# Transposing stick-breaking weights in whole 128-row blocks instead of two 64-row halves

### What does this kernel compute?

```python
def stick_breaking(q, k, v):
    S = q.shape[1]
    scale = SB_DH ** -0.5
    outs = []
    for blk in range(S // SB_BLOCK):          # 128 queries
        t0 = blk * SB_BLOCK
        t1 = t0 + SB_BLOCK
        z = jnp.einsum('bthd,bshd->bhts', q[:, t0:t1], k[:, :t1]) * scale
        valid = jnp.arange(t1)[None, :] < (t0 + jnp.arange(SB_BLOCK))[:, None]
        log_1m = jnp.where(valid, -jax.nn.softplus(z), 0.0)
        log_stick = lax.cumsum(log_1m, axis=3, reverse=True) - log_1m
        a = jnp.where(valid, jnp.exp(jax.nn.log_sigmoid(z) + log_stick), 0.0)
        outs.append(jnp.einsum('bhts,bshd->bthd', a, v[:, :t1]))
    return jnp.concatenate(outs, axis=1)
```

### Which lines change?

A block of 128 queries by 128 keys of one head was transposed in two instructions, one for each half of 64 query partitions; the halves' results went to two PSUM banks (`r`). Now one instruction transposes the block with all 128 partitions, and the two banks hold the two heads (`h`). So `aT` holds a block's 128 queries side by side, and the product with the values reads them in one run instead of two of 64. The transposes of a unit report once instead of twice.

```diff
@@ weights_transposed
-                for n in range(2 * (b1 - b0)):
-                    h, b = divmod(n, b1 - b0)
-                    for r in range(2):
-                        part = slice(64 * r, 64 * r + 64)
-                        last = nc.tensor.transpose(px[:, r, 64 * n:64 * n + 64], sg[part, U % 2, h, b * P:(b + 1) * P], id_f[part, part])
-                        if n == 2 * (b1 - b0) - 1:
-                            last.then_inc(at_tr, 1)
+                for h in range(2):
+                    for b in range(b1 - b0):
+                        last = nc.tensor.transpose(px[:, h, b * P:(b + 1) * P], sg[:, U % 2, h, b * P:(b + 1) * P], id_f[:, :])
+                last.then_inc(at_tr, 1)
@@ times_v
-                        last = nc.tensor.matmul(px[half, 2, 0:P].rearrange("p (r q) -> p r q", r=2), vs[:, g, b, sub, half],
-                                                aT[:, :, 64 * (h * (b1 - b0) + b - b0):64 * (h * (b1 - b0) + b - b0) + 64],
+                        last = nc.tensor.matmul(px[half, 2, 0:P], vs[:, g, b, sub, half],
+                                                aT[:, h, (b - b0) * P:(b - b0 + 1) * P],
                                                 start=(k in FIRST_UNIT and b == b0), stop=(k in LAST_UNIT and b == b1 - 1))
@@ ScalarE's copy
-                    act.wait_ge(at_tr, 2 * (U - 1))
+                    act.wait_ge(at_tr, U - 1)
                     nc.scalar.activation(aT[:, :, 0:w], px[:, 0:2, 0:w], ACT.Copy).then_inc(at_ready, 1)
@@ VectorE, after the last unit
-            dve.wait_ge(at_tr, 2 * ALL_UNITS)
+            dve.wait_ge(at_tr, ALL_UNITS)
```

### What did one profiled run look like?

One profiled execution on the slowest core, in us unless ns is written; L12 is line 12 of the kernel. 1 busy time (PEld: TensorE's weight loads), 2 busy tenths in 40 slices (PEclk: granted clock), 3 DMA queues, 4 the chain that ended last, 5 costly groups with the idle time before them and its releaser, 6 DMA issues.

```text
span 1764.5 us, 25435 instructions
## 1 busy us (share of the span) xinstructions
PE 1708.8 (97%) x9968; PEld 1422.3 (81%) x9968; DVE 906.4 (51%) x1284; ACT 560.7 (32%) x949; POOL 602.3 (34%) x256
## 2 busy tenths in 40 slices
PE   4999999999999999999999999899999999999997
PEld 3877877777989898978888997788888888888876
DVE  6757666776456555542113277636261616253526
ACT  4556666110121212120002175333333333323232
POOL 2012111343332322323333742553535353444420
PEclk8999999999999999999999999999999999999999
DMA  9001001255401111113111545111111112020112
GB/s 362 1 25 49 18 32 61 96 203 168 147 28 49 37 40 45 39 42 124 45 46 48 187 160 179 48 48 49 48 59 36 61 35 71 24 85 16 66 77 114
DMA packets 38159, 135.16 MB, mean 77 GB/s; under 512 B 5940, under 2 KB 6836, under 8 KB 37560
## 3 DMA queue, kind: packets, MB, share of 16 engines
q1 hardware_dynamic: 30240, 109.66, 18.3%
q10 hardware_dynamic: 7832, 24.28, 3.7%
HBM read 121.33 MB, written 12.60 MB: 76 GB/s over the span
## 4 chain that ended last, share of the span: by engine, by line
PE 90%; DVE 5%; issue 1%; ACT 1%; DMA 1%; SPq 1%; POOL 0%; POOLq 0%; ACTq 0%; DVEq 0%
PE ps L533 17%; PE ps L531 17%; PE ps L532 16%; PE ps L906 5%; PE ps L908 5%; PE ps L907 5%; PE ps L610 3%; PE ps L611 3%; PE ps L612 3%; PE ps L786 2%; PE ps L663 2%; PE ps L788 2%; PE ps L787 2%; PE ps L627 1%; PE ps L645 1%
## 5 line engine op out<-in xcount | busy, mean ns | idle before, releaser
L438 POOL TENSOR_TENSOR w_hi<-raw,zero 128x1024 fp32r<-128x1024 f32 x58 | 114.3, 1970 | 468.1 <-PE ps L533 272.1
L533 PE MATMUL ps<-r_hi,w_lo 128*128 128x512 f32 x640 | 254.3, 397 | 0.0
L531 PE MATMUL ps<-r_hi,w_hi 128*128 128x512 f32 x640 | 252.2, 394 | 2.1 <-issue 2.1
L532 PE MATMUL ps<-r_lo,w_hi 128*128 128x512 f32 x640 | 252.0, 394 | 0.0
L531 PE MATMUL ps<-w_hi,a_hi 128*128 128x256 f32 x768 | 219.2, 285 | 1.3 <-POOL w_lo L467 0.7
L533 PE MATMUL ps<-w_hi,a_lo 128*128 128x256 f32 x768 | 215.7, 281 | 0.0
L532 PE MATMUL ps<-w_lo,a_hi 128*128 128x256 f32 x768 | 215.5, 281 | 0.0
L472 POOL TENSOR_TENSOR w_lo<-w,w_hi 128x1024 fp32r<-128x1024 f32 x39 | 100.0, 2564 | 221.3 <-ACT w_hi L1222 221.3
L1714 DVE TENSOR_TENSOR m<-m,ps 128x512 f32<-128x512 f32 x208 | 136.4, 683 | 71.2 <-PE ps L908 70.7
L906 PE MATMUL ps<-w_hi,f_hi 128*128 128x512 f32 x392 | 156.2, 398 | 4.8 <-issue 3.7
L907 PE MATMUL ps<-w_lo,f_hi 128*128 128x512 f32 x392 | 156.0, 398 | 0.0
(11 more groups left out here) (232 smaller groups left out, 3427.8 us busy)
## 6 DMA issues: line engine op xcount, KB each, us to landing
raw<-wstream SPq DMA_DIRECT2D x112, 512.0 KB, 3.7
ada_r<-ada_rows SPq DMA_DIRECT2D x32, 512.0 KB, 4.9
w<-wstream SPq DMA_DIRECT2D x32, 512.0 KB, 3.7
ada_s<-ada SPq DMA_DIRECT2D x7, 1024.0 KB, 17.3
m_dram<-m1s ACTq DMA_DIRECT2D x1, 4096.0 KB, 15.6
m<-m_dram ACTq DMA_DIRECT2D x1, 4096.0 KB, 12.2
x_dram<-m ACTq DMA_DIRECT2D x8, 512.0 KB, 4.3
rl_f<-x_dram ACTq DMA_DIRECT2D x2, 2048.0 KB, 10.3
```

Source lines behind the costliest of these rows:

```text
L438: nc.gpsimd.tensor_tensor(w_hi[:, slot, part], raw[:, h, :], zero[:, 0:1].broadcast_to([P, RAW]), ALU.add).then_inc(w_split, 1)
L531: nc.tensor.matmul(outp, lh, rh, start=(k == 0), stop=False)
L532: nc.tensor.matmul(outp, lh, rl, start=False, stop=False)
L533: last = nc.tensor.matmul(outp, ll, rh, start=False, stop=(k == chunks - 1))
```

### How long did it take before?

| | |
|---|---|
| median of 3 runs | 1765.62 us (1764.76 to 1766.35) |
| profiled execution | 1766.35 us, its span 1764.5 us |
| TensorE matmul busy | 1708.8 us (97%) |
| TensorE weight load busy | 1422.3 us (81%) |
| VectorE busy | 906.4 us (51%) |
| ScalarE busy | 560.7 us (32%) |
| GpSimd busy | 602.3 us (34%) |
| chain that ended last, TensorE's share | 90% |
| transposes of the weights (L645) | 576, from 74.4 to 322.7 us of the span |

### What did the forecast say?

The prediction took TensorE to bound the stick-breaking stage; 288 transposed blocks, each 29 to 44 ns dearer, add 8.4 to 12.7 us, giving an expected 1775.5 us, range 1769 to 1781 us.

### What happened to the run time?

New time over old: 1.0096, so slower.

The change made the kernel slower: 1782.52 us (1780.87 to 1784.28, 5 runs) against 1765.62 us (1763.71 to 1768.89, 5 runs) measured beside it, a ratio of 1.0096 with a 95% interval of 1.0085 to 1.0107, or 16.9 us.

The account below looks back on a forecast made before the run.

Parts of the forecast that it names:

- That TensorE sets the pace in the stage and a dearer transpose reaches the end: Stick-breaking stage, 140 to 192 us: TensorE busy for all 52.00 us at full clock, so transpose cost reaches the end nearly whole.
- The price of a 128-row block, 109 ns by the transposes of x: New weight transposes: each costs TensorE 109 ns, as 12 128x128 float32 transposes of x take 1.31 us.
- The price of a pair of halves, put at 65 to 80 ns: Old weight transposes: two halves filling one block cost 65 to 80 ns, so a block becomes 29 to 44 ns dearer.
- That nothing else is added: Weight transposes: only the dearer 288 blocks count, 8.4 to 12.7 us; halved weight loads are already in the 109 ns.
- That evictions and the product with the values change nothing: Evictions to aT keep their size; attention-value matmuls keep count and columns, and reading 128 values in a row is priced at nothing.
- A faster kernel of about 1760 us: Other side: 576 attention-value matmuls at about 50 ns give back 8 us, cheaper transpose-group starts another 6 us; chance of faster 0.07.
- Its 0.12 us for a group's start (0.64 less 0.52): Transpose groups in 48 units: starting without this 0.12 us would give back another 6 us in the faster case.

### Why the prediction had the right direction and too small a size

The main cause of the 16.9 us: the halved transposes had cost TensorE the time of one half, since the other ran beside it on the other 64 rows of the array, and the whole-block form gave that up. A pair of halves took 62 ns from start to start and a 128-row transpose takes 109 ns; 288 x 47 ns is 13.5 us. By the rows a half streams 64 columns, of a 64x64 identity, where a whole block streams 128. With the upper half's 288 transposes left out of the kernel before, the time stayed at 1764.75 us (ratio 0.9995, 0.9986 to 1.0004), so the second half was free; with the two halves issued in two sweeps, where neighbours lie on the same rows, the kernel before took 1771.83 us instead of 1765.26. The rest of what the transposes grew by, about 5.5 us, comes with a change in the rows in use, from 128 to 64, that each unit has gained ahead of its scores.

**That TensorE sets the pace in the stage and a dearer transpose reaches the end: right.** TensorE stayed without a gap from 140 to 192 us at a granted clock of 1.00, its groups of transposes grew by 18.9 us, and the whole by 16.9 us.

**The price of a 128-row block, 109 ns by the transposes of x: right.** The new transposes stand 109 ns apart.

**The price of a pair of halves, put at 65 to 80 ns: too high.** It made a block 29 to 44 ns dearer; the runs showed 47 ns. The 80 ns were the group's piece of the chain, 0.64 us for 8 pairs, and the 65 ns the time from the first transpose to the scores, 0.52 us, by 8. The piece runs on to the end of the last transpose, past the start of the scores, and the time to the scores contains what the group's start costs, which the change doesn't take away: the second transpose comes about 0.05 us later than the step would have it in both kernels. Only the step from start to start, 62 ns, could be compared with 109 ns, so this term was 13.5 us and not 8.4 to 12.7 us. By itself it would have brought the kernel to about 1779 us, inside the range of 1769 to 1781 us.

**That nothing else is added: wrong, and this is the step that failed.** The sum counted blocks only and put the way from the transposes to the scores at nothing, without a reason. The scores use 64 rows of the array, as the halved transposes did; with 128-row transposes ahead of them there is one more change of shape (of the rows and columns in use) in each unit. From the last transpose to the first score 0.20 us pass where it had been 0.035 us; beyond the block's own price this is 0.12 us in 46 units, about 5.5 us. 13.5 and 5.5 us together account for the 18.9 us by which the groups of transposes grew. The kernel before shows the price at a change that it had already: 0.20 us from the product with the values to the transposes, against 0.03 us where the shape stays. In the kernel after, with the scores put ahead of the transposes where projection matmuls follow, so that this change of shape is gone, a turn of the loop with 8 blocks took 1.82 instead of 2.02 us and the kernel 1778.28 us instead of 1782.52 (ratios to before 1.0070, 1.0057 to 1.0084, and 1.0096, 1.0085 to 1.0107). One extra small 128-row matmul a unit in the kernel before stood 0.18 us ahead of the 64-row transposes; its time, 1775.09 us, can't be told from the 1773.22 us with a 64-row one, behind which the halves no longer start in pairs. What TensorE does in the 0.20 us, and how much of it is the late weight loads of the scores, stays open.

The Trainium skill states the rule under "TensorEngine Tiling (Array Packing)", Key Properties: "Changing tiling mode (not just tile) drains the TensorE", and different tiles can load weights and multiply in parallel. The trace agrees with both: 0.20 us instead of 0.035 us where 128-row transposes are followed by 64-row scores, and halves that start 3 or 4 ns apart; the drain itself no run here shows.

**That evictions and the product with the values change nothing: right.** 16 recorded matmuls of the product took 1.02 us in the chain before and after, so reading two runs of 64 values cost nothing. A faster kernel of about 1760 us, which wanted these matmuls and the start of the transposes' groups to become cheaper, did not come. Its 0.12 us for a group's start (0.64 less 0.52) are no such cost: the piece of 0.64 us runs on to the end of the last transpose, 0.19 us past the start of the scores.

The timed difference is 2 us less than the transposes' 18.9 us. In the profiles part of this is the clock (the execution of before had a mean granted clock of 0.76 from 97 to 104 us, that of after 1.00) and part are shorter waits of TensorE in the stage (2.7 instead of 4.9 us); how it divides in the timed runs wasn't measured.

### What carries over to other kernels?

Fewer TensorE instructions are not less TensorE time: two matmuls that use different rows of the array may cost together what one does, which is seen at once from their starts (3 ns apart, then 62 ns) and not from their durations or their count. Price a form by the step from start to start inside a group, and keep what a group's beginning and end cost apart. Then look at the neighbours: a change of shape between groups took 0.20 us from start to start here, 0.12 us of it beyond the rest in each unit, and the order of the groups decides how many there are.

### What had not been expected of the hardware

Leaving out every second transpose changed the time by less than 0.2%, and one matmul of the next group, by its start the one on the freed rows, began 0.15 us ahead of its partner and ahead of two transposes that stand before it in the program; in all 46 units one began ahead of a transpose in this way. A single small matmul a unit on one half of the rows, 48 in all, made the kernel 8.0 us slower, about 0.17 us each. The transposes behind it no longer started in pairs; whether that or the matmul's own two records cost the time isn't shown. Three changes of the rows or columns in use took 0.18 to 0.20 us between the two starts (from the product to the transposes, from whole-block transposes to the scores, from a 128-row matmul of one column to 64-row transposes), and 0.03 us passed from the mask, or from whole-block transposes, to the projection, where 128 rows and columns stay.
